# Sums of squares taken tile by tile on TensorE, and unused products around two groups of one-column matmuls, in an eight-core encoder layer

## The edit

ACT writes the squares into slots by a table, and waits for the slot's reader. DVE makes one addition (tiles 2 and 3, into tile 2's slot) in place of four. PE takes seven groups of two 512-column matmuls in place of four: tiles 0 and 1 ahead of the `junk` products, then the sum of 2 and 3, then 4, 5, 6 and 7. `keep_clock(n)` issues 3n matmuls of ones with the identity, 128 columns in float32, into bank 2 of PSUM, where nobody reads them: six ahead of `shift_mm(0)`, six behind it, nine behind `shift_mm(1)`. Nothing else changes; SP's list is the same.

```
-SUMMED = 5
+SQ_SLOT = (0, 1, 2, 3, 0, 1, 3, 0)
...
             for t in range(KT):
                 act.wait_ge(sem(f"x_in{t // 2}"), 16)
-                need(act, "sq_sum", t - 3)
-                act.activation(sqt[:, (t - 1) % 3 + 1 if t else 0, :], X[:, t, :], ACT.Square).then_inc(sem("sq"), 1)
+                if t == 6:
+                    act.wait_ge(sem("sq_sum"), 1)
+                elif t > 3:
+                    act.wait_ge(sem("ssq_mm"), (1, 2, 0, 4)[t - 4])
+                act.activation(sqt[:, SQ_SLOT[t], :], X[:, t, :], ACT.Square).then_inc(sem("sq"), 1)
...
-            act.wait_ge(sem("ssq_mm"), 1)
+            act.wait_ge(sem("ssq_mm"), KT - 1)
...
-            for t in range(1, SUMMED):
-                dve.wait_ge(sem("sq"), t + 1)
-                need(dve, "sq_sum", t - 1)
-                dve.tensor_tensor(sqt[:, 0, :], sqt[:, 0, :], sqt[:, (t - 1) % 3 + 1, :], ALU.add).then_inc(sem("sq_sum"), 1)
+            dve.wait_ge(sem("sq"), 4)
+            dve.tensor_tensor(sqt[:, 2, :], sqt[:, 2, :], sqt[:, 3, :], ALU.add).then_inc(sem("sq_sum"), 1)
...
+            def square_sum(t):
+                for hf in range(2):
+                    last = mm(ps[:, 4 + hf, :], ones, sqt[:, SQ_SLOT[t], hf * HALF:(hf + 1) * HALF], start=(t == 0), stop=(t == KT - 1))
+                last.then_inc(sem("ssq_mm"), 1)
+
+            for t in range(2):
+                pe.wait_ge(sem("sq"), t + 1)
+                square_sum(t)
             pe.wait_ge(sem("cond"), 2)
             for k in range(KT):
                 last = mm(ps[:, k // 4, k % 4 * P:(k % 4 + 1) * P], ones, junk[:, k * P:(k + 1) * P], start=(k % 4 == 0))
             last.then_inc(sem("cond"), 1)
...
+            pe.wait_ge(sem("sq_sum"), 1)
+            square_sum(2)
+            for t in range(4, KT):
+                pe.wait_ge(sem("sq"), t + 1)
+                square_sum(t)
+
+            def keep_clock(n):
+                for _ in range(3 * n):
+                    mm(ps[:, 2, 0:P], ones, ident)
+
+            keep_clock(2)
...
                 if t < KT:
                     shift_mm(t)
+                if t < AHEAD:
+                    keep_clock(2 + t)
```

## What the kernel has to compute

```
cond = silu(c)
mod  = cond @ ada_w[l] + ada_b[l]
sh1, sc1, g1, sh2, sc2, g2 = split(mod, 6)
h    = modulate(rms_norm(x, norm_mix_g[l]), sh1, sc1)
     # x * rsqrt(mean(x*x) + eps) * gain * (1 + sc1) + sh1
proj = h @ w_in
```

## Baseline

| | |
|---|---|
| Median of 3 runs | 593.16 us (593.03 to 593.5) |
| Profiled execution | 592.8 us |
| Its span on the slowest core (core 6) | 590.8 us |
| Spans of the other cores | 584.0 (core 5), 589.0 to 590.5 |
| Busy on core 6: PE, DVE, ACT, POOL | 94%, 71%, 55%, 36% |
| Mean granted TensorE clock | 0.977 to 0.990 |

### Its profile

The page is one execution under the profiler, slowest core; times in us unless marked ns, Lnnn a source line. Parts: engine busy times, 40 slices in busy tenths (PEclk is TensorE's granted clock), DMA queues, the critical chain, the costliest instruction groups (busy, mean ns, idle before and its releaser), DMA issues.

```text
span 590.8 us, 10459 instructions; the slowest of 8 cores (584.0 to 590.8 us)
## 1 busy us (share of the span) xinstructions
PE 553.5 (94%) x3915; PEld 491.6 (83%) x3915; DVE 421.3 (71%) x843; ACT 324.3 (55%) x606; POOL 214.6 (36%) x164
## 2 busy tenths in 40 slices
PE   1779999999999999999999999999989889999996
PEld 1468888888898879888989889888988789999995
DVE  2486798998336877896789778885651347888886
ACT  3553524230446988698767977774732274444442
POOL 0000042313055474473637464655000045444441
PEclk9866999999999999999999999999999999999999
DMA  8997569986550002000200002000306199999930
GB/s 231 322 302 195 182 194 303 308 230 190 163 179 0 11 2 72 1 3 9 73 1 3 1 1 73 0 3 1 109 1 213 37 301 335 338 339 341 334 116 36
DMA packets 16545, 82.01 MB, mean 139 GB/s; under 512 B 1648, under 2 KB 2416, under 8 KB 13680
## 3 DMA queue, kind: packets, MB, share of 16 engines
q1 hardware_dynamic: 16496, 81.34, 43.3%
HBM read 80.81 MB, written 0.52 MB: 138 GB/s over the span
## 4 chain that ended last, share of the span: by engine, by line
PE 83%; DVE 8%; ACT 3%; issue 3%; DMA 2%; SPq 0%; DVEq 0%; ACTq 0%
PE ps L1205 79%; DMA X<-xF 2%; PE ps L1300 2%; DVE sh L897 2%; DVE XR L904 1%; PE ps L1507 1%; DVE Pm L935 1%; DVE kk L779 1%; DVE t L781 1%; DVE y L1104 0%; PE ps L1363 0%; ACT pe L466 0%; ACT L596 0%; ACT HI L365 0%; DVE sqt L676 0%
## 5 line engine op out<-in xcount | busy, mean ns | idle before, releaser
L1199 POOL TENSOR_TENSOR dlo<-slot,dhi 128x1024 fp32r<-128x1024 f32 x22 | 52.1, 2369 | 113.8 <-ACT dhi L639 113.8
L1205 PEld LDWEIGHTS ps<-h,slot 128*128 128x128 f32 x704 | 82.0, 191 | 3.6 <-issue 1.7
L1205 PE MATMUL ps<-h,slot 128*128 128x130 f32 x704 | 82.5, 275 | 1.5 <-DVE h L1069 1.5
L489 ACT ACTIVATE XR<-ps 128x512 fp32r<-128x512 f32 x144 | 78.4, 594 | 7.2 <-PE ps L1205 6.0
L689 DVE SCALAR_TENSOR_TENSOR junk<-adat,cond 128x1024 f32<-128x1024 f32 x40 | 60.0, 1499 | 6.9 <-DMA adat<-adaw 4.3
L897 DVE SCALAR_TENSOR_TENSOR sh<-sh,pend,ps 64x64 f32<-64x64 f32 x128 | 35.6, 278 | 33.5 <-PE ps L1205 30.6
L1205 PE MATMUL ps<-XR,Pm 128*128 128x256 f32 (+1 forms) x320 | 54.3, 292 | 0.2 <-DVE XR L904 0.2
L1113 POOL TENSOR_TENSOR wlo<-wraw,whi 128x1024 fp32r<-128x1024 f32 x7 | 18.0, 2572 | 96.5 <-ACT whi L353 96.5
L1205 PE MATMUL ps<-HI,whi 128*128 128x512 f32 x144 | 47.0, 409 | 3.2 <-DVE LO L714 3.2
L1205 PE MATMUL ps<-LO,whi 128*128 128x512 f32 x144 | 46.2, 403 | 0.0
L1205 PE MATMUL ps<-HI,wlo 128*128 128x512 f32 x144 | 46.1, 403 | 0.0
(11 more groups left out here) (244 smaller groups left out, 1313.4 us busy)
## 6 DMA issues: line engine op xcount, KB each, us to landing
slot<-wffn SPq DMA_DIRECT2D x22, 1536.0 KB, 27.0
adat<-adaw SPq DMA_DIRECT2D x40, 512.0 KB, 6.3
wring<-wown SPq DMA_DIRECT2D x5, 1024.0 KB, 7.5
wraw<-wpre SPq DMA_DIRECT2D x9, 512.0 KB, 8.5
X<-xF SPq DMA_DIRECT2D x4, 1024.0 KB, 13.1
adas<-adaw SPq DMA_DIRECT2D x8, 512.0 KB, 15.1
wo<-wout SPq DMA_DIRECT2D x4, 1024.0 KB, 6.2
con<-consts SPq DMA_DIRECT2D x1, 736.0 KB, 11.0
```

Of the source, the lines that this page charges most:

```text
L489: act.activation(XR[:, 4 * g + 2 * b:4 * g + 2 * b + 2, :, :].rearrange("p a b c -> p (a b c)"), ps[:, 2 * g + b, :], ACT.Copy).then_inc(s ...
L1199: pool.tensor_tensor(dlo[:, f % 4, :], slots[f % RING][:, 2 * D:], dhi[:, f % 4, :].bitcast(F32), ALU.subtract).then_inc(sem("dlo"), 1)
L1205: return pe.matmul(dst, lhsT, rhs, start=start, stop=stop, skip_group_check=True)
```

## Expected

PE at half clock was taken as the bound early in the long run. An earlier first block (1.3 us) and full clock (8.3), less losses, gave 8.9: span 581.9, median 584.3 us, range 582.8 to 587.0.

## On the chip

The changed kernel takes 584.81 us (median; 583.85 to 585.11) against 593.16 for the kernel before. These two medians differ by 8.35 us. The forecast was 584.3, in a range of 582.8 to 587.0. The profiled execution takes 584.84 us. Here and in the experiments the ratios rest on the executions of the faster of two states of the chip alone and some of the medians on all, so that a difference of medians and its ratio can part by up to 0.6 us.

What follows compares the result with a forecast made beforehand.

Steps and rivals of the forecast that it cites:

- The clock, 8.3 us: PE's run of 706 matmuls from the first block on: at full clock 136.1 us instead of 144.37, 8.3 us less.
- The sums: Sums of squares on PE: seven groups in place of four end at 26.9 instead of 28.4, 1.5 us earlier.
- the time at half clock: At the start of PE's sums of squares: 3.5 to 5.0 us at half clock, costing 1.75 to 2.5 us.
- From the sums to the first block: 8.05 us: PE's 21 products and two one-column groups take 8.05 us, so the first block starts at 34.95, 1.3 us earlier.
- this bound of mine: Second group's weights land near 31.1; 3.7 us from there to the end of the nine products gives 34.8.
- ACT's waits for slots: ACT's new waits are met: squares of tile 7 need PE's fourth group, done near 21 to 22.
- The end is unchanged: The tail from the end of the run of 706 keeps its 410.2 us in core 6.
- The sum: Core 6: 1.3 + 8.3 - 0.1 = 9.5 us; slowest core, 0.75 lost, hence 8.9; span 590.8 to 581.9.
- the 0.1 taken off before that: Subtracted in core 6's total, 1.3 + 8.3 - 0.1 = 9.5 us.
- The short relapse: Rival: between sums and first block a wait for `adas` drops one core's clock briefly; 586 to 587 us, chance 0.12.
- the full relapse: Rival: the slowest core's clock falls and stays down, losing the 8.3 us; 591.7 to 593.5 us, chance 0.06.
- The slower case: Rival: the clock does not rise during the sums, first block at 54.4, about 611 us; chance 0.03.

Runs made afterwards that it cites:

- early, none ahead: Changed kernel with 28 more 128-column products ahead of everything and without the six ahead of the first one-column group: 584.98 us, ratio 0.9865 to the kernel before.
- none between: Changed kernel without the six products between the two groups of one-column matmuls: 601.95 us, ratio 0.9868 to the kernel before on the same chip.
- none behind: Changed kernel without the nine products behind the second group of one-column matmuls: 607.69 us, ratio 0.9956 to the kernel before on the same chip.
- sums only: Changed kernel without any of the 21 products: 608.73 us, ratio 0.9973 to the kernel before on the same chip.

## Looking back

### Why the prediction was right, and where it was off

- **The clock, 8.3 us: right.** The run from the first block on takes 136.34 us in core 1, forecast 136.1. Both halves of the argument were tested: with the products alone 7.7 us are won, with one-column ones nothing.
- **The sums.** They end at 27.5 in core 1, where I had 26.9 and up to 27.3 as the bound. The term that was mis-sized is the time at half clock: 3.5 to 5.0 us, taken from the kernel before, against 5.7 in core 1 (2 x 2.84) and 3.0 to 6.1 over the cores. The end lies between 26.0 and 27.5 over the cores. In core 1 PE could start at 10.84, not 11.1, which took back a part; that was luck.
- **From the sums to the first block: 8.05 us.** Measured in core 1: 35.66 - 27.48 = 8.18 between the starts of rows, or 8.02 from the modelled end of the sums, which the forecast counted from. It was PE's own way as forecast, 0.4 us behind LO. In no core did the second group have to wait for its weights, so this bound of mine was not needed.
- **ACT's waits for slots.** I said they were met, with the fourth group done near 21 to 22. It was done at 22.5 in core 1, and ACT waited 1.19 us. Six of the eight cores have such a wait, of 0.26 to 1.83 us. It had no cost, but the step as I put it was wrong. It holds in cores 3 and 4, where PE's first eight records took only 5.0 and 4.9 us.
- **The end is unchanged: right.** 410.2 us behind the run, before and after.
- **The sum.** 582.2 of span, forecast 581.9. The forecast has a slip here: 9.5 less 0.75 is 8.75, not 8.9, and with it the span comes to 582.05; the 0.1 taken off before that stands on no row. Around the span lie 2.6 us in this execution, not the 2.0 of before, and the median is that of the profiled execution, not 0.36 above it. So the 0.5 us by which the median missed are 0.3 of span and 0.6 around it, less 0.4.
- **The rivals.** None came in the changed kernel: no core's clock fell between 16.4 and the end of the run. The short relapse was real as a mechanism ("early, none ahead" and "none between"). My condition for it, a wait for `adas` in front of a group, is only half supported: in "early, none ahead" the clock fell with such waits in five cores and held with them in two, and in "none between" it fell in seven cores without one. Something near the full relapse is what "none behind" shows, 6.4 us. The slower case, a clock that does not rise during the sums, was seen nowhere and not tried.

The earlier sums are worth about 1 us beside the products: the gains are 8.6 and 7.7 us, whose intervals overlap, but the traces agree, with first blocks 1.0 us earlier in the mean of the cores. That they are worth more without the products (1.9) is not shown. PE's way of 8.05 us binds with the products and ACT's and DVE's of 7.84 without, which makes up only 0.2 us of it, and the interval of either difference is some 2 us wide.

### What to carry to other kernels

Compare the cores before anything else: one core that is 5 to 7 us faster than seven others at a higher clock is an experiment that has been run already, and it gives both the mechanism and the price. Where a stage in front of a long dense run is made of one-column matmuls and waits, look at the clock in the run behind it and not only at the gaps; a few dense products that nobody reads can be worth far more than they cost, but they are paid in full wherever PE is the bound. And put them right in front of the dense run: there the clock was back within 3.4 us in most cores even where it had fallen. Count them again after each change that moves PE against its transfers.

### What the runs showed of the hardware

- One-column matmuls do not hold TensorE's clock up even when the profile shows no gap on PE at all: the granted clock went from 1.00 to 0.50 at 31.6 us in core 0, with PE busy 17.10 of the 17.10 us before.
- On the chip of the first two batches the granted clock in the FFN stage was 0.81, in all cores of all profiled kernels but for cores 6 and 7 of "sums only" and cores 0 to 3 of "none behind", which stood at 1.00. Here are 100 us of that stage in core 1 of the changed kernel, on that chip (first fence) and in the first measurement (second fence):

```profile
480.00:580.00 100.00, 100.00 (x653) 95.48 (x653) 71.18 (x122) 35.70 (x69) 40.09 (x17) 0.81 0.76 258
```

```profile
475.00:575.00 100.00, 100.00 (x760) 94.17 (x758) 83.08 (x145) 41.66 (x82) 48.98 (x21) 1.00 0.82 276
```

  That is 653 matmuls in 100 us against 760, and 16.5 to 17.4 us more for the three kernels measured on such a chip and on another. The Trainium skill, page "TensorE: Matmul & The Clock Gate", section "Part 1: The HAM clock gate", states a peak-current limiter that takes the whole die to 13/16 of its clock (81.2%) once three of its cores run dense matmuls. The number agrees; the cause was not tested, and two measurements do not fit the rule: the other dense run, from 35 to 170 us, stayed at 1.00 in all eight cores of the changed kernel on the same chip, and in "sums only" cores 4 and 5 stood at 0.81 while cores 6 and 7 of the same die stood at 1.00.
- In the windows the granted clock reads 1.00 ahead of its first change, while the steps between matmuls show half clock (core 1 of the changed kernel, 6.27 us for eight records). At the very start the steps are to be believed.
